# DeltaNet block inverses: from full 128x128 products to 64x64 quarters of the array, on compact tiles

## The edit

- The constants bd16 and e32, e64, e128 go; "blocks" (16x16 diagonal blocks and the identity, each 64 wide) and "joins" (masks of the levels, 32 wide) come.
- NN, X, BT and BB are 64 columns wide for each chunk: partitions 0 to 63 hold the upper left 64x64 block, partitions 64 to 127 the lower right. NNo holds the off-diagonal block, XX the full inverse.
- Rounds 0 to 7 run each product as two 64x64 products, on the array's quarters (0,0) and (64,64). The transposes are matmuls with a 64x64 identity. Rounds 8 and 9 compute only the one off-diagonal block of each direction.
- Evictions take half of the columns. EE and GpSimd's six products for it go; the mask is multiplied where DVE takes out rounds 4 and 6.
- ACT gains the copy of NNo, and four copies from X into XX for each head (two for each d), behind its copies of the rounds. The scan reads XX.
- The first mask product (BT) is two DVE instructions for each d, one for each half of the partitions.
- All engines' loops over the heads are written out.

```diff
...
@@ -97,7 +98,7 @@
     return g is not None and g >= PE_GROUPS
 
 
-CONSTS = ["mean", "one", "eye", "tri0", "tri1", "strict0", "strict1", "bd16", "e32", "e64", "e128", "m16"]
+CONSTS = ["mean", "one", "eye", "tri0", "tri1", "strict0", "strict1", "blocks", "joins", "m16"]
 
 
 NORMS = [(0, 0, 0, "ffn"), (0, 1, 0, "s5"), (0, 2, 0, "ffn"), (1, 0, 0, "ffn"), (1, 1, 0, "gdn"), (1, 2, CTX, "ffn")]
@@ -1343,11 +1345,13 @@
         DTs = sb("DTs", [P, 2, NCH, CH], F32, gst)
         DTi = sb("DTi", [P, 2, 2, CH], F32, gst)
         NT = sb("NT", [P, 2, NCH, CH], F32, gst)
-        NN = sb("NN", [P, 2, NCH, CH], F32, gst)
-        X = sb("X", [P, 2, NCH, CH], F32, gst)
-        BT = sb("BT", [P, 2, NCH, CH], F32, gst)
-        BB = sb("BB", [P, 2, NCH, CH], F32, gst)
-        EE = sb("EE", [P, 2, 3, NCH, CH], F32, gst)
+        NN = sb("NN", [P, 2, NCH, SUB], F32, gst)
+        NNo = sb("NNo", [P, NCH, SUB], F32, gst)
+        X = sb("X", [P, 2, NCH, SUB], F32, gst)
+        XX = sb("XX", [P, 2, NCH, CH], F32, gst)
+        BT = sb("BT", [P, 2, NCH, SUB], F32, gst)
+        BB = sb("BB", [P, 2, NCH, SUB], F32, gst)
+        sb("gst_free", [P, 2 * NCH * CH + 2 * NCH * CH - NCH * SUB], F32, gst)
         at = sb("at", [P, 2, 2, CH], F32, gst)
         S = sb("S", [P, 2, CH], F32, gst)
         r2 = sb("r2", [P, 2, CH], F32, gst)
@@ -1372,7 +1376,7 @@
 
         PER = {"hv": 1, "pc": 3, "zg": 1, "conv": 15, "silu": 3, "square": 2, "sumsq": 2, "root": 2, "recip": 2, "kn": 2,
                "kT": 1, "vT": 1, "vt": 1, "kd": 2, "gram": 2, "zc": 1, "zo": 1, "gcB": 2, "dmin": 2, "dexp": 2, "mask": 6, "nt": 2, "at": 2,
-               "ntT": 2, "nn": 2, "b0": 4, "x0": 2, "ee": 2, "prod": 20, "eva": 12, "evd": 20, "RS": 6, "r2": 6, "TV": 8,
+               "ntT": 3, "nn": 3, "b0": 4, "x0": 2, "xx": 2, "prod": 20, "eva": 12, "evd": 20, "RS": 6, "r2": 6, "TV": 8,
                "vn": 8, "KV": 8, "S": 6, "o1": 4, "oo": 4, "osum": 1, "oss": 2, "oroot": 1, "orec": 1, "on": 1, "oT": 1,
                "yt": 1, "yh": 1, "yl": 1}
         gs_ = {n: sem("g_" + n) for n in PER}
@@ -1475,6 +1479,18 @@
 
 
             return t.rearrange("p (b two j) -> p b two j", two=2, j=16 << level)[:, :, 1 - d, :]
+
+        def sub(i):
+            return slice(SUB * i, SUB * i + SUB)
+
+        bd16, eye_sub = const("blocks")[:, 0:SUB], const("blocks")[:, SUB:2 * SUB]
+
+        def join(level, d):
+            return const("joins")[:, SUB // 2 * (2 * level + d):SUB // 2 * (2 * level + d + 1)]
+
+        def small(pe, dst, lhsT, rhs, at_row, at_col):
+
+            return pe.matmul(dst, lhsT, rhs, start=True, stop=True, tile_position=(SUB * at_row, SUB * at_col))
 
         def project_pe(pe, h, meets_norm=False):
 
@@ -1541,9 +1557,15 @@
                 for d in range(2):
                     need(pe, "nt", h, d + 1)
                     for c in range(NCH):
-                        last = pe.transpose(PS[:, 6 + d, c * CH:(c + 1) * CH], NT[:, d, c, :], const("eye"))
+                        for i in range(2):
+                            last = small(pe, PS[sub(i), 6 + d, c * SUB:(c + 1) * SUB], NT[sub(i), d, c, sub(i)], eye_sub[sub(i), :], i, i)
                     told(last, "ntT")
                 turn_output(h)
+                need(pe, "nn", h, 1)
+                for c in range(NCH):
+                    for d in range(2):
+                        last = small(pe, PS[sub(1 - d), 6, c * SUB:(c + 1) * SUB], NT[sub(d), d, c, sub(1 - d)], eye_sub[sub(d), :], d, 1 - d)
+                told(last, "ntT")
 
                 if not ends:
                     need(pe, "zg", h + 1, 1)
@@ -1560,24 +1582,36 @@
                             need(pe, "evd", h, 2 * (rnd - 1) + d + 1)
                             if rnd - 1 in ACT_ROUNDS:
                                 need(pe, "eva", h, 2 * ACT_ROUNDS.index(rnd - 1) + d + 1)
-                            if rnd == 4:
-                                need(pe, "ee", h, d + 1)
+                            if rnd == 1 and d == 0:
+                                need(pe, "nn", h, 3)
                         todo = [[(BB, BT), (BT, BB)], [(BB, X), (BB, BT), (BT, BB)], [(BB, X), (BT, BB)], [(BB, X)]]
                         level = (rnd - 4) // 2
                         if rnd < 4:
                             for (lt, rt), bank in zip(todo[rnd], banks):
                                 for c in range(NCH):
-                                    last = pe.matmul(PS[:, bank, c * CH:(c + 1) * CH], lt[:, d, c, :], rt[:, d, c, :], start=True, stop=True)
-                        elif rnd % 2 == 0:
+                                    for i in range(2):
+                                        last = small(pe, PS[sub(i), bank, c * SUB:(c + 1) * SUB], lt[sub(i), d, c, :], rt[sub(i), d, c, :], i, i)
+                        elif rnd in (4, 6):
                             for c in range(NCH):
-                                pe.transpose(PS[:, banks[0], c * CH:(c + 1) * CH], X[:, d, c, :], const("eye"))
+                                for i in range(2):
+                                    small(pe, PS[sub(i), banks[0], c * SUB:(c + 1) * SUB], X[sub(i), d, c, :], eye_sub[sub(i), :], i, i)
                             for c in range(NCH):
-                                last = pe.matmul(PS[:, banks[1], c * 64:(c + 1) * 64], EE[:, d, level, c, :],
-                                                 half_columns(X[:, d, c, :], d, level), start=True, stop=True)
+                                for i in range(2):
+                                    last = small(pe, PS[sub(i), banks[1], c * SUB // 2:(c + 1) * SUB // 2], NN[sub(i), d, c, :],
+                                                 half_columns(X[sub(i), d, c, :], d, level), i, i)
+                        elif rnd in (5, 7):
+                            for c in range(NCH):
+                                for i in range(2):
+                                    last = small(pe, PS[sub(i), banks[2], c * SUB // 2:(c + 1) * SUB // 2], BT[sub(i), d, c, :],
+                                                 BB[sub(i), d, c, 0:SUB // 2], i, i)
+                        elif rnd == 8:
+                            for c in range(NCH):
+                                small(pe, PS[sub(d), banks[0], c * SUB:(c + 1) * SUB], X[sub(d), d, c, :], eye_sub[sub(d), :], d, d)
+                                last = small(pe, PS[sub(d), banks[1], c * SUB:(c + 1) * SUB], NNo[sub(1 - d), c, :],
+                                             X[sub(1 - d), d, c, :], 1 - d, d)
                         else:
                             for c in range(NCH):
-                                last = pe.matmul(PS[:, banks[2], c * 64:(c + 1) * 64], BT[:, d, c, :],
-                                                 BB[:, d, 0:2, :].rearrange("p a t -> p (a t)")[:, c * 64:(c + 1) * 64], start=True, stop=True)
+                                last = small(pe, PS[sub(d), banks[2], c * SUB:(c + 1) * SUB], BT[sub(d), d, c, :], BB[sub(d), d, c, :], d, d)
                         told(last, "prod")
 
                 for j in range(NCH):
@@ -1598,8 +1632,9 @@
                             rhs = r2[:, d, :]
                         else:
                             need(pe, "evd", h, 19 + d)
+                            need(pe, "xx", h, d + 1)
                             rhs = vt[:, c, :]
-                        told(pe.matmul(PS[:, (3, 5)[d], 0:CH], X[:, d, c, :], rhs, start=True, stop=True), "TV")
+                        told(pe.matmul(PS[:, (3, 5)[d], 0:CH], XX[:, d, c, :], rhs, start=True, stop=True), "TV")
                     for d in range(2):
                         c = ORDER[d][j]
                         need(pe, "vn", h, 2 * j + d + 1)
@@ -1610,9 +1645,8 @@
                         if j < NCH - 1:
                             last = pe.matmul(PS[:, (0, 2)[d], 0:CH], kd[:, d, c, :], vn[:, d, :], start=True, stop=True)
                         told(last, "KV")
-            with pe.Fori(0, H - 1) as h:
-                head(h, False)
-            head(H - 1, True)
+            for h in range(H):
+                head(h, h == H - 1)
             pe.wait_ge(gs_["osum"], 1 + H)
             turn_output(H)
             need(pe, "yl", H, 1)
@@ -1685,15 +1719,23 @@
                 told(act.activation(vt[:, :, :].rearrange("p c t -> p (c t)"), PS[:, 5, :], ACT.Copy), "vt")
                 for d in range(2):
                     need(act, "ntT", h, d + 1)
-                    told(act.activation(NN[:, d, :, :].rearrange("p c t -> p (c t)"), PS[:, 6 + d, :], ACT.Copy), "nn")
+                    told(act.activation(NN[:, d, :, :].rearrange("p c t -> p (c t)"), PS[:, 6 + d, 0:NCH * SUB], ACT.Copy), "nn")
+                need(act, "ntT", h, 3)
+                told(act.activation(NNo[:, :, :].rearrange("p c t -> p (c t)"), PS[:, 6, 0:NCH * SUB], ACT.Copy), "nn")
                 for n, rnd in enumerate(ACT_ROUNDS):
                     for d in range(2):
                         banks = ((1, 3, 6), (4, 5, 7))[d]
```

(71 more changed lines are left out.)

## The computation

```python
decay = jnp.exp(jnp.where(incl, gcum[..., :, None] - gcum[..., None, :], -jnp.inf))
k_beta = k * beta[..., None]
a_mat = jnp.where(strict, jnp.einsum('bhncd,bhnsd->bhncs', k_beta, k) * decay, 0.0)
lhs = a_mat + jnp.eye(GDN_CHUNK, dtype=a_mat.dtype)
u_val = lax.linalg.triangular_solve(lhs, v * beta[..., None], left_side=True, lower=True)
w_key = lax.linalg.triangular_solve(lhs, k_beta * jnp.exp(gcum)[..., None], left_side=True, lower=True)
...
def step(state, inp):
    qd, kd, uv, wk, at, gl = inp
    v_new = uv - jnp.einsum('bhcd,bhde->bhce', wk, state)
    o = jnp.einsum('bhcd,bhde->bhce', qd, state) + jnp.einsum('bhcs,bhse->bhce', at, v_new)
    state = state * gl[..., None, None] + jnp.einsum('bhcd,bhce->bhde', kd, v_new)
    return state, o
```

## Baseline

| what | value |
|---|---|
| median of three runs | 2397.16 us (2391.68 to 2398.3) |
| the profiled execution | 2396.23 us, span 2394.4 us |
| mean granted TensorE clock | 0.937 |
| PE busy | 2125.5 us (89%), 12486 matmul records |
| DVE busy | 1609.3 us (67%) |
| ACT busy | 704.0 us (29%) |
| POOL busy | 753.5 us (31%) |

### Profiler output for the unedited kernel

One profiled execution on the slowest core, in us unless ns is written; L12 is line 12 of the kernel. 1 busy time (PEld: TensorE's weight loads), 2 busy tenths in 40 slices (PEclk: granted clock), 3 DMA queues, 4 the chain that ended last, 5 costly groups with the idle time before them and its releaser, 6 DMA issues.

```text
span 2394.4 us, 34067 instructions
## 1 busy us (share of the span) xinstructions
PE 2125.5 (89%) x12486; PEld 1810.5 (76%) x12486; DVE 1609.3 (67%) x2255; ACT 704.0 (29%) x992; POOL 753.5 (31%) x588
## 2 busy tenths in 40 slices
PE   4998998963889899999899999869999999888997
PEld 1777777743868688887688888668888888778997
DVE  8976877843434885859894854647777777745555
ACT  2221221230133321212331222333434434324432
POOL 2254755733523120203320202303333322323123
PEclk8999999986679899999999999969999999888999
DMA  7364653649943344535353532210111111003553
GB/s 291 141 230 157 211 190 132 211 143 198 273 116 117 140 170 146 183 133 184 114 203 125 196 108 88 74 53 19 35 35 35 35 35 35 0 18 128 186 177 105
DMA packets 104690, 309.62 MB, mean 129 GB/s; under 512 B 27681, under 2 KB 39457, under 8 KB 95137
## 3 DMA queue, kind: packets, MB, share of 16 engines
q1 hardware_dynamic: 89392, 285.80, 36.1%
q10 hardware_dynamic: 12528, 12.33, 1.7%
q0 software_dynamic: 2688, 10.42, 1.1%
HBM read 280.26 MB, written 28.25 MB: 129 GB/s over the span
## 4 chain that ended last, share of the span: by engine, by line
PE 58%; issue 16%; DVE 11%; POOL 8%; DMA 2%; ACT 2%; SPq 2%; DVEq 1%; ACTq 0%; POOLq 0%
PE PS L228 36%; PE PS L219 5%; PE PS L220 5%; PE PS L221 5%; POOL EE L1898 2%; DVE wlo L260 2%; DMA vwS<-vwd 1%; POOL DTs L1888 1%; PE PS L1176 1%; DVE t L940 1%; POOL X L1894 1%; SPq L1096 1%; DVE bx L941 1%; DVE bx L939 1%; DVE rstd L375 1%
## 5 line engine op out<-in xcount | busy, mean ns | idle before, releaser
L228 PE MATMUL PS<-hh,whi 128*128 128x512 f32 (+1 forms) x1792 | 511.5, 367 | 48.2 <-DVE hl L396 35.2
L260 DVE TENSOR_TENSOR wlo<-raw,whi 128x1024 fp32r<-128x1024 f32 x328 | 487.5, 1527 | 86.4 <-ACT whi L254 83.4
L228 PE MATMUL PS<-hl,whi 128*128 128x512 f32 (+1 forms) x1792 | 506.6, 364 | 0.0
L228 PE MATMUL PS<-hh,wlo 128*128 128x512 f32 (+1 forms) x1792 | 505.7, 364 | 0.0
L254 ACT ACTIVATE whi<-raw 128x1024 fp32r<-128x1024 f32 x328 | 328.9, 1051 | 309.8 <-PE PS L221 283.7
L228 PEld LDWEIGHTS PS<-hh,whi 128*128 128x128 f32 x1792 | 323.4, 192 | 111.0 <-issue 52.1
L228 PEld LDWEIGHTS PS<-hl,whi 128*128 128x128 f32 x1792 | 325.8, 192 | 52.8
L228 PEld LDWEIGHTS PS<-hh,wlo 128*128 128x128 f32 x1792 | 325.1, 191 | 52.7
L585 POOL CAST hidh<-gt 128x512 f32 (+2 forms) x88 | 63.3, 719 | 883.6 <-DVE gt L534 883.6
L219 PE MATMUL PS<-hidh,whi 128*128 128x512 f32 (+1 forms) x704 | 262.3, 373 | 35.5 <-DVE x L570 24.4
L220 PE MATMUL PS<-hidl,whi 128*128 128x512 f32 (+1 forms) x704 | 259.2, 368 | 0.0
(11 more groups left out here) (298 smaller groups left out, 2945.5 us busy)
## 6 DMA issues: line engine op xcount, KB each, us to landing
modw<-in_mod_w SPq DMA_DIRECT2D x72, 1024.0 KB, 4.9
raw<-in_w_gdn SPq DMA_DIRECT2D x32, 512.0 KB, 4.1
cxd<-cx POOLq DMA_DIRECT2D x16, 576.0 KB, 4.5
cxS<-cxd SPq DMA_DIRECT2D x8, 1152.0 KB, 7.0
raw<-in_w_f0p0a SPq DMA_DIRECT2D x16, 512.0 KB, 6.5
vwd<-vws ACTq DMA_DIRECT2D x16, 512.0 KB, 7.0
raw<-in_w_f0p1a SPq DMA_DIRECT2D x16, 512.0 KB, 6.7
raw<-in_w_glu SPq DMA_DIRECT2D x16, 512.0 KB, 4.2
```

Of the source, the lines that this page charges most:

```text
L228: ended = pe.matmul(dst, of[:, slot, c:c + P], moving, start=first and part_ == 0, stop=last and part_ == 2)
L260: dve.tensor_tensor(wlo[:, s, c], raw[:, s, c], whi[:, s, c].bitcast(F32), ALU.subtract)\
```

## Expected

VectorE was taken to bound the rounds after the change, at about 20 us for 28.4; that gain of 8.4 us and 0.6 from halved masks gave 9 us a head, 72 on eight: 2325 us, range 2295 to 2362.

## Measured

New time over old: 0.9636, so faster.

The kernel after takes 2304.20 us (median of four runs, 2298.43 to 2305.79). The kernel before took 2394.42 us beside it (median of four runs). The ratio is 0.9636, with a 95% interval of 0.9608 to 0.9664, about 90 us less. The profiled execution has a span of 2304.0 us (before 2394.4) and a mean granted clock of 0.928.

A forecast was written before the change was run, and what follows sets the result against it.

The forecast's parts named there:

- TensorE bounds the rounds before: In the inverse's rounds before the change, 28.4 us per head, TensorE has hardly a gap; VectorE and GpSimd have room.
- VectorE bounds them after: In the rounds after the change, VectorE's evictions and convolution steps become the bound, at about 20 us per head.
- TensorE needs at most 22 us for about 500 records, and less if the quarters overlap: Rounds after the change: TensorE's demand per head, from 44 ns for each record in the S5 stage.
- Rounds of 20 us: Rounds of one head after the change: about 20 us in place of 28.4, a gain of 8.4.
- The first ten pairs of eviction and convolution step: VectorE in the rounds: 256-column evictions, each with a convolution step, start 1.0 us apart as pairs, 10 us for ten.
- the five with the shorter step: VectorE in the rounds: five more pairs of eviction and a shorter convolution step, about 4 us.
- The last five evictions: End of the rounds: five evictions with their waits on TensorE and ScalarE, about 5 to 6 us.
- 0.6 us ahead of the rounds: Ahead of each head's rounds: the halved masks give perhaps 0.6 us.
- The copies into XX, a few tenths: Ahead of the scan: the copies into XX cost a few tenths of a us.
- 72 us in all: Whole kernel: a gain of 9 us on a head, 72 us on eight heads.
- Quarters that don't overlap, 2570 us: Rounds: small records cost as much as large, 500 take 50 us per head, kernel near 2570 us; slower overall had 0.05.
- Instruction fetch as a risk: Heads written out: instruction fetch named as a smaller risk, without a size.

## Review

### Why the prediction was right

The main cause is that two quarters of TensorE's array work at the same time on the two diagonal blocks. A pair of 64x64 products for the four chunks takes 0.47 us, where one product on the full array took 0.89 us. With the same number of equally small matmuls all on one quarter, a product took 0.93 us at full clock and the kernel 2468.6 us, slower than the 2389.2 us of the kernel before beside it. Halving the sizes is thus worth nothing by itself: with one quarter an estimate of the rounds at full clock is 28.7 us for each head, and with two they take 18.4 us for 28.4 before. The overlap gives the whole of that only together with a relieved VectorE (the last point below). In the run on one quarter both matmuls of a pair also wrote the same place in PSUM, but with the products ordered quarter by quarter, to different places, records of one quarter came 0.06 us apart too. The Trainium skill, "TensorEngine Tiling (Array Packing)", Key Properties, says that different tiles can load weights and multiply in parallel. The trace agrees: 29 ns for each record on two quarters, 58 ns on one.

Point by point:

- **TensorE bounds the rounds before: right.** The kernel before without GpSimd's six products for each head (the products read unmasked blocks instead) took 0.9998 of its time, although its slowest convolution step fell from 1.84 to 0.74 us: VectorE then waited for TensorE instead.
- **VectorE bounds them after: right for their middle, 8.3 of 18.4 us.** There the chain of waits goes from eviction to convolution step to eviction without a gap. Slower TensorE products lengthen the rounds too (20.6 us at 0.57 us for each product, with the products ordered quarter by quarter), so both engines lie close to the bound.
- **TensorE needs at most 22 us for about 500 records, and less if the quarters overlap: the number held, the reading under it didn't.** The 44 ns for each record came from the S5 stage, at a clock of 0.71. Its matmuls load 128 rows, and they already go turn by turn to two halves of the array's columns: L1149 writes to `PS[64 * g2:64 * g2 + 64, ...]` with g2 = 0, 1 innermost. So the 44 ns can't be taken as the price without overlap. On one quarter a record took 58 ns even at full clock, and 500 of them take 29 us, as much as the rounds before. That the quarters did overlap, 29 ns for each record, made the 22 us safe; the prediction treated as a bonus what the gain depends on, and in that it was lucky.

```profile
L1149 PE MATMUL PS<-U,vwS 128*64 128x64 f32 x512 | 25.3, 287 | 66.6 <-DMA vwS<-vwd 48.8 <-DMA U<-hd 17.8
```

- **Rounds of 20 us: 1.6 us too long.** The first ten pairs of eviction and convolution step were put at 10 us and took 10.3 (1749.71 to 1760.02); the five with the shorter step at 4 us and took 3.65. The last five evictions, put at 5 to 6 us, took 2.5: the last level computes one block in each direction and has no convolution step beside it, and each hand-over between TensorE and VectorE or ScalarE there costs about 0.6 us. The 2.0 us from the first product to the first eviction were missing from the sum. The two misses are the terms that were mis-sized, and they partly cancel.
- **0.6 us ahead of the rounds: measured 0.6.** The copies into XX, a few tenths: measured as a wait of 0.22 us ahead of the scan's first product, within the rounds' 18.4, and one of 0.41 us ahead of its second. The second costs nothing that can be seen: the kernel before waited 0.23 us there, and the scan takes 12.09 us in both.
- **72 us in all: measured 88 in the heads, 90 in the whole.** 8 x 10.0 us in the rounds for 8 x 8.4 is 13 us of it. The clock gave about 3 us net: before, three heads' rounds took 29.3 us (a clock of 0.94) and the last head's 30.7 (0.90), and after, one scan took 14.0 us for 12.1 (0.76).
- **Quarters that don't overlap, 2570 us: it didn't happen.** The S5 records were no test of it, as they were made with two halves of the array in turn. Its price was too high: forced onto one quarter, records came 58 ns apart at full clock and not 100. That kernel's 2468.6 us include a clock that fell in the rounds (in one head to 0.50 for the last 17 of its 36 us).
- **Instruction fetch as a risk: none seen.** The kernel before with its heads written out took 1.0014 of its time (0.9994 to 1.0035).
- **The relief of VectorE, told as a side effect, is a condition of the gain.** With GpSimd's six products added again the kernel after took 2354.1 us for 2304.2, and with ScalarE's and VectorE's evictions at the old width 2332.5 us. In heads at full clock the rounds grew by 3.2 and 2.6 us, and in others the clock fell as well. Over half of the 90 us would be lost without the first. The Trainium skill, "TensorEngine Tiling (Array Packing)", PSUM Bottleneck, says that tiling speeds up TensorE but not the copy out of PSUM, which may become the bottleneck after a fourfold speedup. Here a product became 1.9 times as fast, and VectorE, which also has the convolution steps, is busy for 16.6 of 18.4 us: the trace agrees.

Not settled: how the fall of the clock is brought about. The runs show it beside longer waits of TensorE, and with one quarter in use beside no wait at all (TensorE busy for 13.40 of 13.40 us at 0.50). Nor was the last level on one block undone by itself; rounds 8 and 9 take 2.7 us (1763.39 to 1766.13) for 4.4 before (1793.51 to 1797.87).

### What to carry to other kernels

Small fp32 products with a block-diagonal operand belong on different quarters of the array, issued turn by turn: 29 ns for each record, against 36 with the same products ordered quarter by quarter and 58 on one quarter. A rate per record taken from another stage holds only for the way in which that stage spreads its matmuls over the array, so that should be read first. A cost on an engine that isn't the bound is free only until the bound moves: six GpSimd products for each head were worth nothing before the change and 50 us behind it, so a side cost should be removed together with the main one, and priced against the new bound.

### What the runs showed of the hardware that was not expected

- With the products of rounds 0 to 7 on one quarter only, the granted clock fell to 0.50 while TensorE was busy without a gap (13.40 of 13.40 us, records 104 to 109 ns apart, where they were 58 ns apart at full clock).
- 64x32 products cost nearly what 64x64 ones do: 16 records take 0.44 us for 0.47 on two quarters (1760.86 to 1761.30) and 0.91 for 0.93 on one.
- The Trainium skill, "TensorE: Matmul & The Clock Gate", Part 1, has a floor of about 25 ns from start to start, however few the columns. The means here lie above it (27.5 ns for 64x32 on two quarters, 57 ns on one), but single records don't keep to it: with the products ordered quarter by quarter, a record of one quarter and one of the other both start at 1871.38 us (to 0.01 us). The measurement decides: between two quarters there is no such floor.
- A convolution step of VectorE, which reads two SBUF tensors, took 1.42 us for 0.74 while GpSimd ran its products, and an eviction from PSUM of 256 columns in the same stretch kept its 0.41 us.
